# Sample attention: TensorE writes the mean squares on all query rows, the correction runs on 512 columns, GpSimd squares the guess

## The chip, the cores and the metric

The kernel runs on one core of one Trainium2 chip, in one launch. The metric is the device time of that core in microseconds: 2669.09 us before the change, the median of three runs from 2668.96 to 2672.12. A core has TensorE (PE; its weight loads are listed as PEld), VectorE (DVE), ScalarE (ACT), GpSimd (POOL) and SyncE (SP), which here only issues transfers. The five have queues of their own and wait for each other by semaphores.

## The reference

The whole program is one inference step of a two-layer decoder for a prompt group and a sample group. What matters here is the attention of the sample group in layer 1: eight sequences with eight new tokens each, 16 heads in four key groups, head size 64, against 4096 cached tokens that lie in pages of 128. Every key row is normalised by its own root mean square before it meets the query:

```
def rms_norm(x, g):
    y = xf * lax.rsqrt(jnp.mean(xf * xf, axis=-1, keepdims=True) + EPS)
    return (y * g.astype(jnp.float32)).astype(x.dtype)
...
ks = rms_norm(kv[..., 0, :], k_norm[1])        # selected blocks, from the page table
s2 = jnp.einsum('btghd,bgtnrd->bgthnr', q, ks)
s2 = s2 - slopes * dist
p2 = masked_softmax(s2, ok)
o_s = jnp.einsum('bgthnr,bgtnrd->btghd', p2, vs)
...
kw = rms_norm(full_w[:, :, 0], k_norm[2])      # the window branch, the same way
```

A third branch over compressed blocks supplies the importance by which 16 of the blocks of 64 tokens are chosen.

## The kernel before

`sample_attention` works through the cache in chunks of 512 keys (`KEYS`, four pages). A sequence has eight chunks of cache (`NCHK`) and one of window, nine in all (`TURN`), so eight sequences make 72 chunks. The 32 query rows of a key group (4 heads by 8 tokens) stand on 32 partitions, four groups on 128, and a chunk's scores are one tile of 128 by 512. The gain of the key norm is in the queries (`qs`). The root is taken out of the product: raw scores are multiplied afterwards by one over the root mean square of each key, which depends on the key and its group, not on the query row.

For chunk n the steps of the kernel before are, with their lines in it:

- ScalarE squares the keys (L2710, 1024 columns).
- TensorE sums the squares of 64 features (`means`, L2407). It uses 16 matmuls of 128 columns with a shifted column of ones, so that the mean of page a of group g falls on a partition of its own and one tile of 128 by 128 holds all means. Row strip and column strip are chosen by `g ^ 1`, the strips that the scores do not use.
- ScalarE takes ln (L2698) and exp of minus a half of it (L2700), which is a guess of the inverse root, and squares the guess (L2704); all on 128 columns.
- VectorE corrects the guess by one Newton step in two instructions (L2640 and L2643) on 128 columns. The step's factor of minus a half is in the matrix `sel`.
- TensorE copies each corrected root to the 32 rows of its group with four matmuls against `sel` (`spreads`, L2416), and ScalarE takes the result out of PSUM (L2691, 128 by 512).
- TensorE makes the raw scores (`scores`, L2396). VectorE multiplies them by the spread roots (L2629), then adds the distance and block mask and takes the least in a custom instruction (helper `negated`, L2365). The mask of a cache chunk is built by GpSimd (L2667).
- ScalarE takes the exponential (L2724), TensorE turns the tile (`turns`, L2424), VectorE or ScalarE by turns takes it out of PSUM (L2651, L2718), TensorE multiplies by the values (`values`, L2434) and ScalarE keeps the result (L2685).

The order is written by hand. A loop over ticks t runs in each engine's queue; in one tick an engine serves several chunks at different steps, and queues are strictly in order. A tick of TensorE holds `spreads(t-1)`, `means(t+1)`, `scores(t)`, some work for the next or the last sequence (`tensor_side`), `turns(t-2)` and `values(t-3)`. A tick of VectorE holds the two instructions on the scores of chunk t-1, the two corrections for t+1, `vector_side`, and the copy out of PSUM. GpSimd has nothing but masks here. Most tiles have two buffers, by n mod 2; pages come by SyncE into a ring of eight.

Of the kernel before, what the change touches and what calls it, by code (L numbers as in the profile page):

```python
# [26 lines left out]
P = 128  # L27
# [4 lines left out]
HD = 64  # L32
# [125 lines left out]
def host_consts():  # L158
# [42 lines left out]
    a = np.arange(4)[None, :, None]  # L201
    sel = (p[:, None, None] == 32 * (p // 32 ^ 1)[None, None] + a) * -0.5
    one = np.broadcast_to((np.arange(64) == 31) / HD, (P, 64))
    return out, tri, np.concatenate([sel.reshape(P, -1), one, rel[:, 0:64], rel[:, PAST:], step], 1).astype(np.float32)
# [2081 lines left out]
SAW = Map(AT2W.at)  # L2286
for _k in range(SLOTS - 2):
    SAW.put(f"ring{_k}", GROUP * 512)
# [8 lines left out]
for _n, _k in [("sq0", 1024), ("sq1", 1024), ("pt0", KEYS), ("pt1", KEYS), ("rm0", KEYS), ("rm1", KEYS), ("m0", P),  # L2297
               ("m1", P), ("r0", P), ("r1", P)]:
    SAQ.put(_n, _k)
# [6 lines left out]
for _n, _k in [("sel", GROUP * P), ("one", 64), ("rel", 64), ("reln", TS), ("step", PAST // 64), ("s3", 256), ("pct", 256), ("pn", P), ("u", P), ("imp", 72), ("impa", 72),  # L2306
               ("impb", 72), ("bl0", 72), ("bl1", 72)]:
    SAX.put(_n, _k)
assert SAX.at <= ATT["vtok"] + 2048


def sample_attention(c):
# [19 lines left out]
    mean, inv, u = [w[f"m{k}"] for k in range(2)], [w[f"r{k}"] for k in range(2)], w["u"]  # L2332
# [4 lines left out]
    sel, one = c.v(SAX["sel"], GROUP, P), w["one"]  # L2337
# [5 lines left out]
    raw, spread, turn, meansq, out, near, aside = bank[0:2], bank[2], bank[3], bank[4], bank[5], bank[6], bank[7]  # L2343
# [56 lines left out]
    def means(pe, n):  # L2400
        pe.wait_ge(*A.at(seg, f"sq{n}"))
        if n >= 1:
            pe.wait_ge(*V.at(seg, f"u{n - 1}"))
        xx = squares[n % 2]
        for a in range(GROUP):
            for g, pair, r, cols in groups:
                mm = pe.matmul(meansq[32 * (g ^ 1):32 * (g ^ 1) + 32, 0:P], one[r, 31 - a:63 - a], xx[r, a, pair],  # L2407
                               start=a == 0, stop=a == GROUP - 1)
        mm.then_inc(*T.step(f"ms{n}"))

    def spreads(pe, n):
        pe.wait_ge(*V.at(seg, f"r{n}"))
        if n >= 1:
            pe.wait_ge(*A.at(seg, f"spread{n - 1}"))
        for a in range(GROUP):
            mm = pe.matmul(spread[:, P * a:P * (a + 1)], sel[:, a], inv[n % 2], start=True, stop=True)  # L2416
        mm.then_inc(*T.step(f"rb{n}"))
# [176 lines left out]
    with nc.Block() as block:  # L2594
        @block.sync
        def _(sp):
            sp.dma_start(c.v(SAX["sel"], SAX["s3"] - SAX["sel"]), d["spread"]).then_inc(*tables.more())
            sp.wait_ge(*V.at(seg, "zeroed"))
            load_new(sp, 0)
            load_new(sp, 1)  # L2600
            for n in range(last):
                if n % TURN == 4 and n // TURN + 2 < NB:
                    sp.wait_ge(*T.at(seg, f"npv{n // TURN}"))
                    load_new(sp, n // TURN + 2)
                load_chunk(sp, n)

        @block.vector
        def _(v):
# [10 lines left out]
            for k in (1, 2):  # L2619
                v.tensor_scalar(qs[k], qs[0], c.col("knorm", k), None, ALU.mult).then_inc(*V.step("queries"))  # L2620
            v.wait_ge(*tables.all())
            for t, i, k in ticks():
                if 0 <= t - 1 < last:
# [4 lines left out]
                    v.wait_ge(*A.at(seg, f"spread{n}"))  # L2628
                    v.tensor_tensor(x, x, raw[n % 2], ALU.mult).then_inc(*V.step(f"t{n}"))  # L2629
# [25 lines left out]
        def _(g):  # L2655
            G.begin(seg)
            g.wait_ge(*tables.all())
            for n in range(last):
                i, ch = n // TURN, n % TURN
                if ch == NCHK:  # L2660
                    continue
# [3 lines left out]
                if n >= 1:  # L2665
                    g.wait_ge(*A.at(seg, f"spread{n - 1}"))
# [7 lines left out]
        def _(act):  # L2674
# [3 lines left out]
            for t, i, k in ticks():  # L2678
# [7 lines left out]
                if 0 <= t - 1 < last:  # L2686
                    n = t - 1
                    act.wait_ge(*T.at(seg, f"rb{n}"))
                    if n >= 2:
                        act.wait_ge(*T.at(seg, f"turn{n - 2}"))  # L2690
                    act.activation(probs[n % 2], spread, ACT.Copy).then_inc(*A.step(f"spread{n}"))  # L2691
                if 0 <= t + 1 < last:
# [9 lines left out]
                    if n >= 1:  # L2702
                        act.wait_ge(*V.at(seg, f"u{n - 1}"))
                    act.activation(u, r, ACT.Square).then_inc(*A.step(f"rs{n}"))  # L2704
# [25 lines left out]
        def _(pe):  # L2730
# [166 lines left out]
```

## Time and profile before

| | us |
|---|---|
| median of three runs | 2669.09 |
| span of the profiled execution | 2669.6 |
| TensorE busy over the whole span | 2464.9 (92%) |
| VectorE, ScalarE, GpSimd busy | 1342.2, 864.6, 756.4 |
| sample attention, first squares to last result | about 1829 to 2146 |

The span is that of one execution taken by the profiler, on its own 0.5 us above the median. A row of the timeline has the start in us from the beginning of the span, the duration, the engine, the line, the operation, what it writes and reads, how many are merged, and in brackets the idle time of the engine before it and what ended that. L2365 and L268 are helpers, so their rows say little without the tile's shape. TensorE runs at one of two clocks; the profile gives the granted one as a share of full speed.

### The profile page before, as it was taken

The page shows a single profiled execution, that of the slowest core. Times are in us where ns is not written, and L with a number is a line of the kernel's source. Part 1 is how long each engine was busy: PE and PEld are TensorE (multiplying, and loading weights), DVE is VectorE, ACT ScalarE, POOL GpSimd, SP SyncE. Part 2 cuts the span into 40 slices and gives each one's busy share as a digit, 9 for nine tenths or more (in the row PEclk, how much of TensorE's full clock was granted, in tenths as well). Part 3 has the DMA queues.
Part 4 walks back from the last instruction along what each step waited for, and adds up shares of the span by engine and source line. Part 5 has one row for each costly group of instructions (what it writes and reads, how often), then busy time and mean ns, then how long its engine had stood idle before and what let it go on. Part 6 is the DMA issues. An engine that isn't in the chain of part 4 may idle for free. (4 is left out here: it accounts for less than half of the span.)

```text
span 2669.6 us, 61509 instructions
## 1 busy us (share of the span) xinstructions
PE 2464.9 (92%) x25232; PEld 1972.4 (74%) x25232; DVE 1342.2 (50%) x2793; ACT 864.6 (32%) x1975; POOL 756.4 (28%) x452
## 2 busy tenths in 40 slices
PE   5999799986899999989999898998999988999998
PEld 3777699964699999944544385555767767999998
DVE  7216655534477772022233425774777715777700
ACT  2205343313122121110111125765888802212210
POOL 0001000110266765200000003772222204767641
PEclk8999899978899999999999897997999988999999
DMA  2111000011222223151988210005777611222231
GB/s 105 56 63 56 8 4 12 28 72 40 74 71 79 86 74 120 47 228 39 335 316 292 104 48 1 2 2 186 251 254 256 208 62 63 83 81 84 89 102 61
DMA packets 109441, 276.47 MB, mean 104 GB/s; under 512 B 13657, under 2 KB 14554, under 8 KB 107290
## 3 DMA queue, kind: packets, MB, share of 16 engines
q1 hardware_dynamic: 109210, 273.19, 29.5%
q8 instruction: 170, 2.79, 0.4%
q14 instruction: 61, 0.50, 0.1%
HBM read 264.42 MB, written 16.97 MB: 105 GB/s over the span
## 5 line engine op out<-in xcount | busy, mean ns | idle before, releaser
L299 PE MATMUL ps<-parts 128*128 128x288 f32 x6144 | 818.4, 295 | 4.6 <-POOL parts L268 4.6
L299 PEld LDWEIGHTS ps<-parts 128*128 128x128 f32 x6144 | 817.3, 188 | 5.6 <-POOL parts L268 5.6
L268 POOL TENSOR_TENSOR parts<-kept,parts 128x1024 fp32r<-128x1024 f32 (+1 forms) x120 | 320.3, 2670 | 118.1 <-ACT parts L263 110.9
L273 POOL TENSOR_TENSOR parts<-kept 128x1024 fp32r<-128x1024 f32 (+1 forms) x92 | 190.5, 2071 | 399.5 <-DMA kept<-in_wall 205.8
L2192 POOL TENSOR_SCALAR mix<-mix 128x128 f32<-128x128 f32 (+3 forms) x128 | 136.4, 1084 | 561.8 <-DVE mix L2166 561.8
L1601 PE MATMUL ps<-mix,kept 128*128 128x512 f32 (+1 forms) x544 | 227.9, 577 | 2.9 <-DMA mix<-in_cmp_pool 2.9
L1601 PEld LDWEIGHTS ps<-mix,kept 128*128 128x128 f32 x544 | 100.6, 192 | 123.6 <-issue 119.7
L1540 DVE TENSOR_TENSOR kept<-kept,ps 128x576 f32<-128x576 f32 x16 | 12.1, 756 | 251.1 <-PE ps L299 251.1
L2667 POOL TENSOR_TENSOR mix<-mix 128x512 f32<-128x512 f32 x64 | 67.0, 1046 | 249.6 <-ACT mix L2691 195.8
L682 PE MATMUL ps<-mix 128*128 128x288 f32 x512 | 126.4, 410 | 2.7 <-DVE mix L487 2.4
L682 PEld LDWEIGHTS ps<-mix 128*128 128x128 f32 x512 | 98.2, 192 | 30.9 <-DVE mix L487 2.8
L1453 ACT ACTIVATE kept<-kept 128x576 f32<-128x576 f32 x44 | 30.3, 688 | 275.0 <-DVE kept L1526 275.0
L1514 DVE TENSOR_SCALAR kept<-kept 128x512 f32<-128x512 f32 x44 | 69.0, 1568 | 85.9 <-ACT kept L1450 85.5
L263 ACT ACTIVATE parts<-kept 128x1408 fp32r<-128x1408 f32 (+1 forms) x44 | 49.6, 1128 | 192.7 <-PE ps L299 140.0
L1760 PE MATMUL ps<-mix,kept 128*128 128x512 f32 (+1 forms) x240 | 106.5, 604 | 5.3 <-DVE kept L1818 5.3
L1613 DVE COPY mix<-ps 64x256 f32<-64x256 f32 (+1 forms) x68 | 24.6, 401 | 158.6 <-PE ps L1601 158.0
L1004 ACT ACTIVATE mix<-ps 64x128 f32<-64x128 f32 (+4 forms) x180 | 58.5, 351 | 135.3 <-DVE mix L970 36.8
L1760 PEld LDWEIGHTS ps<-mix,kept 128*128 128x128 f32 (+1 forms) x240 | 43.5, 183 | 65.5 <-issue 59.0
L1870 ACT ACTIVATE kept<-ps 64x256 f32<-64x256 f32 (+1 forms) x68 | 21.6, 367 | 210.0 <-PE ps L1601 209.6
L1526 DVE SCALAR_TENSOR_TENSOR kept<-kept 128x64 f32<-128x64 f32 x88 | 86.8, 986 | 0.0
L2416 PE MATMUL ps<-mix 128*128 128x128 f32 x576 | 84.7, 291 | 0.0
L2407 PE MATMUL ps<-mix 64*32 64x128 f32 x2304 | 80.2, 277 | 2.1 <-ACT mix L2710 2.1
(454 smaller groups left out, 4710.0 us busy)
## 6 DMA issues: line engine op xcount, KB each, us to landing
mix<-in_cmp_pool SPq DMA_DIRECT2D x256, 256.0 KB, 5.0
mix<-in_slc_pool SPq DMA_DIRECT2D x192, 256.0 KB, 3.5
kept<-in_wall SPq DMA_DIRECT2D x88, 512.0 KB, 3.2
mix<-in_wall SPq DMA_DIRECT2D x48, 512.0 KB, 3.2
kept<-in_wdown SPq DMA_DIRECT2D x32, 704.0 KB, 4.0
kept<-in_slc_pool SPq DMA_DIRECT2D x64, 256.0 KB, 3.5
out_s_win<-in_state_win SPq DMA_DIRECT2D x1, 8064.0 KB
mix<-in_wkv SPq DMA_DIRECT2D x8, 768.0 KB, 9.4
```

The lines of the kernel that those rows point to most:

```text
L268: return e.tensor_tensor(low.bitcast(F32R), whole, high, ALU.subtract)
L273: e.tensor_tensor(high.bitcast(F32R), whole, c.c("one").to_broadcast([P, whole.shape[1]]), ALU.mult).then_inc(*steps.step())
L299: mm = pe.matmul(out, l[:, f, :].bitcast(F32R), m[:, first + f, a:b].bitcast(F32R), start=first + f == 0 and k == 0, stop=last and f == n ...
L682: mm = pe.matmul(c.ps[z % 2][:, o:o + b - a], ring[z % 2][:, k], xis[n][:, k, a:b], start=k == 0, stop=k == FT - 1)
L1514: v.tensor_scalar(out, gp[k][:, 0:SEQ], convw(0, m), convb(m), ALU.mult, ALU.add).then_inc(*V.step())
L1526: v.scalar_tensor_tensor(out=gs, in0=sam(gp[k], tap, TS), scalar=convw(tap, m), in1=gs, op0=ALU.mult, op1=ALU.add).then_inc(*V.step(f"conv ...
L1601: mm = pe.matmul(o[:, 512 * k:512 * k + 4 * n], w[:, k, j], x, start=j == 0, stop=j == 7)
L1760: mm = pe.matmul(bank[n % 7][0:m, :], x[:, f, t * P:t * P + m], wkv[:, f, br, :], start=f == 0, stop=f == FT - 1)
L2192: g.tensor_scalar(x, x, fac[n % 2][:, par, 0:1], None, ALU.mult).then_inc(*G.step(f"scaled{n}"))
L2407: mm = pe.matmul(meansq[32 * (g ^ 1):32 * (g ^ 1) + 32, 0:P], one[r, 31 - a:63 - a], xx[r, a, pair], start=a == 0, stop=a == GROUP - 1)
L2416: mm = pe.matmul(spread[:, P * a:P * (a + 1)], sel[:, a], inv[n % 2], start=True, stop=True)
L2667: g.tensor_tensor(masks[n % 2].rearrange("p (a n) -> p a n", n=64), rel.unsqueeze(1).to_broadcast([P, 8, 64]), blocks[i % 2][:, 8 * ch:8 * ...
```

## The change

The means leave TensorE already on the query rows. Four matmuls with a 64 by 32 block of 1/64 and 512 moving columns write the mean of each key on all 32 rows of its group, and `spreads` with its matrix goes, as does ScalarE's copy. Logarithm and exponential run on 128 by 512, and the two instructions of the correction as well. The square of the guess moves from ScalarE to GpSimd. The factor of minus a half goes into the queries. The correction of chunk t is now done in tick t, not a tick ahead. The means have two PSUM banks, the one used before and that of `spread`.

```diff
         xx = squares[n % 2]
-        for a in range(GROUP):
-            for g, pair, r, cols in groups:
-                mm = pe.matmul(meansq[32 * (g ^ 1):32 * (g ^ 1) + 32, 0:P], one[r, 31 - a:63 - a], xx[r, a, pair],
-                               start=a == 0, stop=a == GROUP - 1)
+        for g, pair, r, cols in groups:
+            mm = pe.matmul(meansq[n % 2][cols, :].rearrange("p (a n) -> p a n", a=GROUP), one[r], xx[r, :, pair],
+                           start=True, stop=True)
         mm.then_inc(*T.step(f"ms{n}"))
-
-    def spreads(pe, n):
...
-            mm = pe.matmul(spread[:, P * a:P * (a + 1)], sel[:, a], inv[n % 2], start=True, stop=True)
...
-                    v.wait_ge(*A.at(seg, f"spread{n}"))
-                    v.tensor_tensor(x, x, raw[n % 2], ALU.mult).then_inc(*V.step(f"t{n}"))
+                    if n >= 2:
+                        v.wait_ge(*T.at(seg, f"turn{n - 2}"))
+                    v.wait_ge(*V.at(seg, f"r{n}"))
+                    v.tensor_tensor(x, inv[n % 2], raw[n % 2], ALU.mult).then_inc(*V.step(f"t{n}"))
...
-                if 0 <= t + 1 < last:
-                    n = t + 1
-                    m, r = mean[n % 2], inv[n % 2]
-                    v.wait_ge(*A.at(seg, f"rs{n}"))
-                    v.scalar_tensor_tensor(out=m, in0=meansq[:, 0:P], scalar=EPS, in1=u, op0=ALU.add,
+                if 0 <= t < last:
+                    n = t
+                    m, r = error[n % 2], inv[n % 2]
+                    v.wait_ge(*G.at(seg, f"square{n}"))
+                    v.scalar_tensor_tensor(out=m, in0=meansq[n % 2], scalar=EPS, in1=m, op0=ALU.add,
                                            op1=ALU.mult).then_inc(*V.step(f"u{n}"))
...
-            for n in range(last):
-                i, ch = n // TURN, n % TURN
-                if ch == NCHK:
+            for t in range(-1, last):
+                n = t + 1
+                if n < last:
+                    g.wait_ge(*A.at(seg, f"root{n}"))
+                    if n >= 2:
+                        g.wait_ge(*V.at(seg, f"r{n - 2}"))
+                    g.tensor_tensor(error[n % 2], inv[n % 2], inv[n % 2], ALU.mult).then_inc(*G.step(f"square{n}"))
+                n, i, ch = t, t // TURN, t % TURN
+                if t < 0 or ch == NCHK:
                     continue
...
-                if n >= 1:
-                    g.wait_ge(*A.at(seg, f"spread{n - 1}"))
                 g.tensor_tensor(masks[n % 2].rearrange("p (a n) -> p a n", n=64),
...
-                if 0 <= t - 1 < last:
-                    n = t - 1
-                    act.wait_ge(*T.at(seg, f"rb{n}"))
-                    if n >= 2:
-                        act.wait_ge(*T.at(seg, f"turn{n - 2}"))
-                    act.activation(probs[n % 2], spread, ACT.Copy).then_inc(*A.step(f"spread{n}"))
...
-                        act.wait_ge(*T.at(seg, f"rb{n - 2}"))
-                    act.activation(r, meansq[:, 0:P], ACT.Ln, bias=c.c("eps")).then_inc(*A.step())
+                        act.wait_ge(*V.at(seg, f"t{n - 2}"))
+                    act.activation(r, meansq[n % 2], ACT.Ln, bias=c.c("eps")).then_inc(*A.step())
                     act.wait_ge(*A.own())
-                    act.activation(r, r, ACT.Exp, scale=-0.5).then_inc(*A.step())
-                    act.wait_ge(*A.own())
-                    if n >= 1:
-                        act.wait_ge(*V.at(seg, f"u{n - 1}"))
-                    act.activation(u, r, ACT.Square).then_inc(*A.step(f"rs{n}"))
+                    act.activation(r, r, ACT.Exp, scale=-0.5).then_inc(*A.step(f"root{n}"))
...
-                if 0 <= t - 1 < last:
-                    spreads(pe, t - 1)
```

GpSimd's queue in this stage, first before, then with the change. L2667 of the kernel before is the mask; with the change L2657 is the square of the guess and L2664 the mask (`mix` and `kept` are regions of on-chip memory).

```order
101 L2192 TENSOR_SCALAR mix<-mix 128x384 x4
102 L2192 TENSOR_SCALAR mix<-mix 128x512 x4
103 L2181 UNCONDITIONAL_BRANCH
104 L2654 UNCONDITIONAL_BRANCH
105 L2667 TENSOR_TENSOR mix<-mix 128x512 x64
106 L2594 UNCONDITIONAL_BRANCH
```

```order
104 L2647 UNCONDITIONAL_BRANCH
105 L2657 TENSOR_TENSOR kept<-mix 128x512
106 L2657 TENSOR_TENSOR mix<-kept 128x512
107 L2664 TENSOR_TENSOR mix<-mix 128x512
108 L2657 TENSOR_TENSOR kept<-mix 128x512
```

The 64 masks stood alone; now a square for the next chunk stands ahead of each mask, and 72 squares are added in all.

VectorE's queue from the scores of one chunk to those of the next, before and with the change. L2629 (now L2622) multiplies the raw scores, L2365 is the custom instruction and its read-out, L2640 and L2643 (now L2633 and L2636) are the two halves of the correction, and the rest is the work for another sequence.

```order
1498 L2629 TENSOR_TENSOR mix<-mix,ps 128x512
1499 L2365 ISA mix<-mix 128x512
1500 L2365 ISA mix 128x1
1501 L2640 SCALAR_TENSOR_TENSOR mix<-ps,mix 128x128
1502 L2643 SCALAR_TENSOR_TENSOR mix<-mix 128x128
1503 L2533 TENSOR_REDUCE mix<-ps 128x64
```

```order
1496 L2622 TENSOR_TENSOR mix<-mix,ps 128x512
1497 L2365 ISA mix<-mix 128x512
1498 L2365 ISA mix 128x1
1499 L2633 SCALAR_TENSOR_TENSOR mix<-ps,mix 128x512
1500 L2636 SCALAR_TENSOR_TENSOR kept<-mix,kept 128x512
1501 L2524 TENSOR_REDUCE mix<-ps 128x64
```

The sequence of kinds is the same; the two instructions of the correction have four times the columns, and they now serve the chunk that is multiplied in the next tick.

## Rows read from the trace of the kernel before

**Rows 1.** The page's first line.

```profile
span 2669.6 us, 61509 instructions
```

**Rows 2.** Stretches: length, busy us (instructions) by engine, clock, DMA share, GB/s.

```profile
core 0: us, PE busy (x) PEld busy (x) DVE busy (x) ACT busy (x) POOL busy (x), PEclk, DMA share, GB/s
1845.00:2125.00 280.00, 275.98 (x5979) 197.60 (x5961) 208.62 (x610) 249.34 (x648) 63.41 (x61) 1.00 0.76 246
```

**Rows 3.** Waits, 1845 to 2125: waiter, releaser, total us, times, longest.

```profile
DVE mix L2629 <- ACT mix L2691: 52.7, 43, 2.5
ACT mix L2698 <- PE ps L2407: 16.4, 39, 1.3
```

**Rows 4.** Timeline of one chunk's interval on TensorE, and its neighbours.

```profile
1967.56 1.16 PE L2416 MATMUL ps<-mix 128*128 128x128 f32 x8
...
1968.65 0.75 PE L2407 MATMUL ps<-mix 64*32 64x128 f32 x20
...
1969.14 0.64 PE L2396 MATMUL ps<-kept,mix 64*32 64x512 f32 x4
...
1969.40 0.57 ACT L2691 ACTIVATE mix<-ps 128x512 f32<-128x512 f32 x1
1969.60 0.61 PE L2396 MATMUL ps<-kept,mix 64*32 64x512 f32 x4
...
1970.08 0.69 DVE L2629 TENSOR_TENSOR mix<-mix,ps 128x512 f32<-128x512 f32 x1 [0.69 <-ACT mix L2691]
...
1970.14 0.66 PE L2424 MATMUL ps<-kept,mix 128*128 128x128 f32 x4
1970.14 1.04 POOL L2667 TENSOR_TENSOR mix<-mix 128x512 f32<-128x512 f32 x1 [3.03 <-ACT mix L2691]
...
1970.91 0.82 DVE L2365 CUSTOM_DVE_ANT_0 mix<-mix 128x512 f32<-128x512 f32 x1
1971.31 0.19 PEld L2416 LDWEIGHTS ps<-mix 128*128 128x128 f32 x1
```

**Rows 5.** Groups, 1845 to 2125, ScalarE: count, busy us, mean ns, idle before.

```profile
L2710 ACT ACTIVATE mix<-mix 128x1024 f32<-128x1024 f32 x51 | 53.4, 1047 | 0.0
...
L2691 ACT ACTIVATE mix<-ps 128x512 f32<-128x512 f32 x67 | 39.6, 590 | 6.5 <-PE ps L2416 5.9
L2698 ACT ACTIVATE mix<-ps,kept 128x128 f32<-128x128 f32 x68 | 25.0, 367 | 16.9 <-PE ps L2407 16.4
L2700 ACT ACTIVATE mix<-mix 128x128 f32<-128x128 f32 x68 | 21.2, 311 | 2.2
L2704 ACT ACTIVATE mix<-mix 128x128 f32<-128x128 f32 x68 | 21.1, 310 | 2.1
```

**Rows 6.** Groups, 1845 to 2125, VectorE.

```profile
L2365 DVE CUSTOM_DVE_ANT_0 mix<-mix 128x512 f32<-128x512 f32 x61 | 48.6, 797 | 8.8
L2629 DVE TENSOR_TENSOR mix<-mix,ps 128x512 f32<-128x512 f32 x68 | 46.8, 688 | 56.2 <-ACT mix L2691 52.7 <-PE ps L2396 1.8 <-PE ps L2407 0.8
...
L2643 DVE SCALAR_TENSOR_TENSOR mix<-mix 128x128 f32<-128x128 f32 x68 | 19.9, 293 | 2.4
L2640 DVE SCALAR_TENSOR_TENSOR mix<-ps,mix 128x128 f32<-128x128 f32 x68 | 19.2, 282 | 0.6 <-ACT mix L2704 0.6
```

**Rows 7.** Timeline, first MLP: VectorE and GpSimd, both with two SBUF operands.

```profile
718.47 2.40 POOL L273 TENSOR_TENSOR parts<-kept 128x1024 fp32r<-128x1024 f32 x1
...
719.77 1.72 DVE L268 TENSOR_TENSOR parts<-kept,parts 128x576 fp32r<-128x576 f32 x1
...
720.95 2.78 POOL L268 TENSOR_TENSOR parts<-kept,parts 128x1024 fp32r<-128x1024 f32 x1
...
738.24 0.75 DVE L1524 SCALAR_TENSOR_TENSOR kept<-kept 128x512 f32<-128x512 f32 x1 [0.15 <-DVE kept L1520]
```

**Rows 8.** Timeline: a custom instruction with GpSimd idle.

```profile
1975.28 0.69 DVE L2365 CUSTOM_DVE_ANT_0 mix<-mix 128x512 f32<-128x512 f32 x1
```

**Rows 9.** Stretches after the last chunk's means; columns as in Rows 2.

```profile
2131.00:2141.00 10.00, 7.61 (x178) 5.45 (x174) 7.39 (x19) 5.32 (x14) 0.00 (x0) 1.00 0.01 2
2141.00:2154.80 13.80, 4.60 (x40) 3.11 (x32) 4.24 (x13) 0.60 (x3) 0.00 (x0) 0.51 0.21 77
```

More of the change, by code:

```diff
@@ L200, in host_consts @@
     step = c["srow"] * (np.arange(PAST // 64)[None] * 64).astype(np.float32)
[L201 to L204, printed above, removed]
+    one = np.full((P, 32), 1.0 / HD)
+    return out, tri, np.concatenate([one, rel[:, 0:64], rel[:, PAST:], step], 1).astype(np.float32)
 class Core:
@@ L2286 @@
 SAW = Map(AT2W.at)
+SPARE = MEM["x"] + 2 * GROUP * 512
 for _k in range(SLOTS - 2):
@@ L2296 @@
 SAQ = Map(AT2["q"])
-for _n, _k in [("sq0", 1024), ("sq1", 1024), ("pt0", KEYS), ("pt1", KEYS), ("rm0", KEYS), ("rm1", KEYS), ("m0", P),
-               ("m1", P), ("r0", P), ("r1", P)]:
+for _n, _k in [("sq0", 1024), ("sq1", 1024), ("pt0", KEYS), ("pt1", KEYS), ("rm0", KEYS), ("rm1", KEYS), ("e1", KEYS)]:
     SAQ.put(_n, _k)
@@ L2305 @@
 SAX = Map(ATT["vtok"])
-for _n, _k in [("sel", GROUP * P), ("one", 64), ("rel", 64), ("reln", TS), ("step", PAST // 64), ("s3", 256), ("pct", 256), ("pn", P), ("u", P), ("imp", 72), ("impa", 72),
-               ("impb", 72), ("bl0", 72), ("bl1", 72)]:
+for _n, _k in [("one", 32), ("rel", 64), ("reln", TS), ("step", PAST // 64), ("s3", 256), ("pct", 256), ("pn", P),
+               ("imp", 72), ("impa", 72), ("impb", 72), ("bl0", 72), ("bl1", 72), ("r0", KEYS)]:
     SAX.put(_n, _k)
 assert SAX.at <= ATT["vtok"] + 2048
+SAX.of["e0"] = (MEM["rs"], KEYS)
+SAX.of["r1"] = (SPARE, KEYS)
 def sample_attention(c):
@@ L2331, in sample_attention @@
     masks = [w[f"rm{k}"] for k in range(2)]
-    mean, inv, u = [w[f"m{k}"] for k in range(2)], [w[f"r{k}"] for k in range(2)], w["u"]
+    inv, error = [w[f"r{k}"] for k in range(2)], [w[f"e{k}"] for k in range(2)]
     oc = [c.v(SAW[f"oc{k}"], PIECES, HD) for k in range(2)]
@@ L2336, in sample_attention @@
     qs = [c.v(SAQS[f"qs{k}"], 2, NB, 32) for k in range(3)]
-    sel, one = c.v(SAX["sel"], GROUP, P), w["one"]
+    one = w["one"]
     s3, pct, pn, n16, oa = w["s3"], c.v(SAX["pct"], 2, P), w["pn"], w["n16"], w["oa"]
@@ L2342, in sample_attention @@
     bank = [c.ps[k // 2][:, 512 * (k % 2):512 * (k % 2 + 1)] for k in range(8)]
-    raw, spread, turn, meansq, out, near, aside = bank[0:2], bank[2], bank[3], bank[4], bank[5], bank[6], bank[7]
+    raw, meansq, turn, out, near, aside = bank[0:2], [bank[2], bank[4]], bank[3], bank[5], bank[6], bank[7]
     rows = [slice(0, HD), slice(HD, P)]
@@ L2401, in means @@
         pe.wait_ge(*A.at(seg, f"sq{n}"))
-        if n >= 1:
-            pe.wait_ge(*V.at(seg, f"u{n - 1}"))
+        if n >= 2:
+            pe.wait_ge(*V.at(seg, f"u{n - 2}"))
         xx = squares[n % 2]
-        for a in range(GROUP):
-            for g, pair, r, cols in groups:
-                mm = pe.matmul(meansq[32 * (g ^ 1):32 * (g ^ 1) + 32, 0:P], one[r, 31 - a:63 - a], xx[r, a, pair],
-                               start=a == 0, stop=a == GROUP - 1)
+        for g, pair, r, cols in groups:
+            mm = pe.matmul(meansq[n % 2][cols, :].rearrange("p (a n) -> p a n", a=GROUP), one[r], xx[r, :, pair],
+                           start=True, stop=True)
         mm.then_inc(*T.step(f"ms{n}"))
-    def spreads(pe, n):
-        pe.wait_ge(*V.at(seg, f"r{n}"))
-        if n >= 1:
-            pe.wait_ge(*A.at(seg, f"spread{n - 1}"))
-        for a in range(GROUP):
-            mm = pe.matmul(spread[:, P * a:P * (a + 1)], sel[:, a], inv[n % 2], start=True, stop=True)
-        mm.then_inc(*T.step(f"rb{n}"))
     def turns(pe, n):
@@ L2596, in _ @@
         def _(sp):
-            sp.dma_start(c.v(SAX["sel"], SAX["s3"] - SAX["sel"]), d["spread"]).then_inc(*tables.more())
+            sp.dma_start(c.v(SAX["one"], SAX["s3"] - SAX["one"]), d["spread"]).then_inc(*tables.more())
             sp.wait_ge(*V.at(seg, "zeroed"))
@@ L2619, in _ @@
             for k in (1, 2):
-                v.tensor_scalar(qs[k], qs[0], c.col("knorm", k), None, ALU.mult).then_inc(*V.step("queries"))
+                v.tensor_scalar(qs[k], qs[0], c.col("knorm", k), -0.5, ALU.mult, ALU.mult).then_inc(*V.step("queries"))
             v.wait_ge(*tables.all())
@@ L2664, in _ @@
                     g.wait_ge(*V.at(seg, f"n{n - 2}"))
-                if n >= 1:
-                    g.wait_ge(*A.at(seg, f"spread{n - 1}"))
                 g.tensor_tensor(masks[n % 2].rearrange("p (a n) -> p a n", n=64),
```

2 lines of the change are left out of this document (1 added, 1 removed).

## The prediction

> **What bounds the kernel now.** I read the first line of the page [rows 1], the stretches [rows 2], the waits [rows 3], one chunk in the timeline [rows 4], and the groups of ScalarE and VectorE [rows 5, 6]. The stage's steady part is 1845 to 2125 us. Of its 280 us TensorE is busy 275.98 at the full clock, VectorE 208.62, ScalarE 249.34 and GpSimd 63.41 [rows 2]. ScalarE has 68 logarithms (L2698) in it [rows 5], so a chunk takes 280/68 = 4.12 us. TensorE never waits: the others wait for it, ScalarE for the means (16.4 us) and VectorE for the spread roots (52.7 us), which come through TensorE and ScalarE [rows 3]. A chunk without side work takes TensorE 3.75 us, from the spreading at 1967.56 to the next at 1971.31 [rows 4]; the remaining 275.98 − 68 × 3.75 = 21 us are side work.
>
> **TensorE: 45 us go.** The spreading takes 1968.65 − 1967.56 = 1.09 us and goes whole. The means are issued from 1968.65, and the scores begin at 1969.14, before the means are through: the two use different strips of the array, so means cost 0.49 us of the queue. Four matmuls of 512 columns start 0.46 us after the four before them (1969.14, 1969.60) [rows 4], so the new means, two passes of four, cost 0.92. They stand in the very strips of the scores and can't run beside them. Net 0.43 − 1.09 = −0.66 us a chunk: TensorE needs 276 − 45 = 231 of 280 us and is no longer the bound.
>
> **ScalarE: 18 us go.** The copy (590 ns) and the square (310) leave. Widening from 128 to 512 columns costs by the slope between 128 and 1024 columns, (1047 − 310)/896 × 384 = 0.32 us each for logarithm and exponential (367 and 311 now) [rows 5]. That is −0.27 us a chunk, 231 us in the end; off the path.
>
> **VectorE: 59 us come, and it has room for 56.** The first half of the correction reads PSUM; at 512 columns I take 688 ns of L2629, which has the same operands, in place of 282. The second half reads two operands in SBUF; L1524, the same operation of 512 columns, took 0.75 us alone [rows 7], in place of 293 ns [rows 6]; if it is like L2629 it is 0.69, 4 us less in all. So 68 × (0.406 + 0.457) = 59 us are added to 208.6, 267.6 us of work. Of today's 280 − 208.6 = 71.4 us without work, 56.2 stand before L2629 [rows 6] and are mostly the wait for the spread roots, which goes. The other 15 are short stops between instructions that need each other (8.8 before the custom instruction alone) and stay. The sum is 282.8. In it are 61 × (797 − 690) ns = 6.5 us which the custom instruction loses to GpSimd today: alone it takes 0.69 [rows 8]. Without that VectorE's floor is 276.3 us, by itself 3.7 us under today's 280. What decides is what it then loses to GpSimd.
>
> **GpSimd: doubled, and VectorE waits behind it.** In the interval shown GpSimd's mask runs from 1970.14 to 1971.18; the custom instruction, issued at 1970.91, ends at 1971.73, 0.55 after GpSimd's end instead of 0.69 after its issue [rows 4]. So a VectorE instruction with two SBUF operands does not go on until GpSimd's ends; only its first 0.14 us are hidden. It works both ways: L268 of VectorE, issued at 719.77 during a GpSimd instruction that ended at 720.87, ended at 721.49, and GpSimd's next, issued at 720.95, took 2.78 us against 2.40 [rows 7]. They alternate. L2629, with one operand in PSUM, ran at 1970.08 beside the mask in its usual 0.69 [rows 4]; so the multiplication and the first half of the correction lose nothing.
>
> GpSimd gets 68 squares beside 61 masks. A square is not in the trace; I take the mask's 1.04, the same form. Then GpSimd holds 134 us of about 305, a share of 0.44. Per chunk two VectorE instructions can meet it, the custom one and the second half of the correction, 136 in all. One that arrives at a random moment of a 1.04 us instruction waits on average 0.9²/(2 × 1.04) = 0.39 us. That is 136 × 0.44 × 0.39 = 23 us. Its bounds are 0 (they never meet) and 136 × 0.90 = 122 us (each arrives just behind a start). I take 23, since nothing ties the phases.
>
> The Trainium skill (SBUF — State Buffer, "Who interferes with whom") calls this an exclusive lock: whoever issues first holds the shared ports for its whole instruction and the other blocks fully. By its letter nothing of the blocked instruction would be hidden, half of 1.04 us would be lost at each meeting, and the term would be 136 × 0.44 × 0.52 = 31 us; the row with 0.55 after GpSimd's end speaks for the smaller one.
>
> **A new wait.** GpSimd's mask stands behind the square, and the square behind the exponential. From the multiplication of chunk n−1, which frees the buffer of the roots, the chain is: L2629 0.69, handover 0.11 (1969.97 to 1970.08), logarithm 0.69, exponential 0.63, handover to GpSimd 0.17 (1969.97 to 1970.14), square 1.04, mask 1.04, handover 0.11, in all 4.48 us. The custom instruction that needs this mask stands one interval and 0.83 us (1970.08 to 1970.91) behind that multiplication [rows 4]. So the interval can't be under 3.65 us, and each time VectorE holds GpSimd up by its 0.55 us, or a wait of the like, it comes nearer: 4.2 with one, 4.75 with two. In some chunks VectorE will wait for the mask. Between 0 and 0.6 us a chunk, I take 0.12, 8 us in all.
>
> **Sum.** 276.3 + 23 + 8 = 307 us in place of 280, +27. At the two ends the path of a single chunk loses the spreading, the copy and the square on ScalarE (1.16 + 0.59 + 0.31) and gains 1.04 on GpSimd, 0.86 on VectorE, 0.64 on ScalarE: +0.5, about 1 us in all. The smaller table of constants is on nobody's path by more than tenths. 2669.6 + 28 = 2697.6 for the profiled execution, which lies 0.5 above the median: 2697 us.
>
> **Rivals.**
>
> *TensorE's clock falls; slower still.* TensorE would be busy some 3.09 + 0.31 of 4.5 us, 0.76. From 2131 to 2141 it was busy 7.61 of 10 us and kept the full clock; behind that, busy 4.60 of 13.8, it had 0.51 [rows 9]. Ticks with the long VectorE work of a sequence's end lie between. At half speed a chunk would need 2 × 3.4 = 6.8 us on TensorE. If a fifth of the 305 us ran so, 61 us would hold 9 chunks in place of 13.5, and 4.5 × 4.5 = 20 us more would come: 2717 (a tenth 2707, two fifths 2737). For it speaks that intervals will be uneven, against it the first of the two rows. [...]
>
> *No change.* VectorE and GpSimd fall into step, so that they hardly meet. Then VectorE's floor of 276.3 stands: −3.7 + 1, 2666 us. For it speaks that the order is fixed and repeats every nine chunks, against it that GpSimd starts when ScalarE is done, not when VectorE pauses.
>
> *Faster.* VectorE takes its stops of 15 us while it waits for the port anyway, and the second half of the correction takes 0.69: 276.3 − 4 − 8 = 264, that is −15, 2654 us. It decides from the point where the loss at the port is under 0.10 us a chunk, what the custom instruction alone loses today with half as much on GpSimd. Against it stands just that.
>
> **How the numbers follow.** A difference of 0.2%, 5 us, is what a measurement of this kernel tells from none. My forecast, VectorE bound and held by GpSimd, has 0.66; the clock 0.14; no change 0.10; faster 0.10. Slower is 0.80, the same 0.10, faster 0.10. The forecast's own range is 2676 to 2720, the port term between 5 and 46 us. The range of 8 in 10 takes in no change below and two fifths at half clock above: 2666 to 2737.
>
> **What would show it.** In the trace after: VectorE without long waits in the steady part, with about 268 us of work stretched by the port, the custom instruction and L2636 with means well over 0.69 and 0.75; L2633 and L2622 at 0.69; GpSimd's two lines at 1.04 or more and often held up; TensorE waiting before the means about 0.7 us a chunk; an interval near 4.5 us. If L2636 and the custom instruction stay under 0.80 the port term was wrong; if the granted clock is under 0.95 in the stage, the first rival has come; if ScalarE or TensorE never waits, the bound did not move.

## The result, and the profile after

| | us |
|---|---|
| before, median of 4 runs beside it | 2669.03 (2667.86 to 2672.12) |
| with the change, median of 4 runs | 2713.71 (2708.6 to 2717.88) |
| ratio, 95% interval | 1.0158 [1.0137, 1.0178] |
| predicted | 2697, range 2666 to 2737 |

Slower by 1.6%, some 45 us. The page's first line of the kernel after, and then its stretches; the first of them is the stretch of [rows 2].

```profile
span 2710.4 us, 56689 instructions
```

```profile
core 0: us, PE busy (x) PEld busy (x) DVE busy (x) ACT busy (x) POOL busy (x), PEclk, DMA share, GB/s
1845.00:2125.00 280.00, 213.20 (x3381) 94.26 (x3380) 255.15 (x556) 211.49 (x461) 147.48 (x114) 0.97 0.69 224
2021.00:2026.30 5.30, 3.14 (x52) 1.32 (x52) 5.05 (x11) 3.05 (x8) 2.31 (x3) 1.00 0.69 226
2026.30:2029.70 3.40, 2.91 (x16) 0.58 (x16) 3.05 (x11) 2.39 (x8) 2.12 (x2) 0.51 0.77 253
2169.70:2193.60 23.90, 11.61 (x117) 8.33 (x118) 7.93 (x25) 2.24 (x8) 0.00 (x0) 0.50 0.13 45
```

TensorE is at 213 of 280 us where it had 276; VectorE rose from 209 to 255, with only 60 chunks in the stretch instead of 68, and GpSimd from 63 to 147. How much longer the stage is, the first and the last exponential of its 72 chunks tell. One line of each kernel, before and after (duration least, median, greatest; then first and last start):

```profile
L2724 ACT ACTIVATE mix<-mix x72: 706/712/726, 1847.6 to 2138.3; 128x512 f32<-128x512 f32 x72
```

```profile
L2711 ACT ACTIVATE mix<-mix x72: 702/710/722, 1847.3 to 2173.2; 128x512 f32<-128x512 f32 x72
```

That is 290.7 us before and 325.9 after, +35.2. I call this the stage's length below. Of the longer span, 2710.4 − 2669.6 = 40.8 us, the other 5.6 lie outside it.

The waits after, as [rows 3] (1845 to 2125 us):

```profile
PEld ps L2406 <- ACT mix L2697: 67.4, 53, 2.9
POOL mix L2657 <- DVE kept L2633: 53.8, 19, 3.4
...
ACT kept L2689 <- DVE mix L2622: 38.2, 20, 2.7
...
DVE mix L2365 <- POOL mix L2664: 10.2, 15, 1.1
```

TensorE, ScalarE and GpSimd now wait, and the chains lead to VectorE, whose only long wait is for the mask. The groups of VectorE, as [rows 6], and of GpSimd, same stretch:

```profile
L2365 DVE CUSTOM_DVE_ANT_0 mix<-mix 128x512 f32<-128x512 f32 x55 | 38.2, 694 | 15.9 <-POOL mix L2664 10.2
L2636 DVE SCALAR_TENSOR_TENSOR kept<-mix,kept 128x512 f32<-128x512 f32 x30 | 24.1, 805 | 1.0
L2636 DVE SCALAR_TENSOR_TENSOR mix<-kept,mix 128x512 f32<-128x512 f32 x30 | 23.1, 770 | 1.0
L2633 DVE SCALAR_TENSOR_TENSOR kept<-ps,kept 128x512 f32<-128x512 f32 x30 | 20.7, 688 | 0.0
...
L2572 DVE TENSOR_TENSOR mix<-mix 128x768 f32<-128x768 f32 x6 | 10.1, 1678 | 0.2
L2519 DVE SCALAR_TENSOR_TENSOR mix<-mix 128x255 f32<-128x255 f32 x7 | 8.0, 1146 | 0.2
L2578 DVE TENSOR_REDUCE mix<-mix 128x64 f32<-128x768 f32 x5 | 7.6, 1521 | 0.2
L2516 DVE TENSOR_SCALAR mix<-mix 128x255 f32<-128x255 f32 x7 | 6.6, 938 | 0.2
...
L2555 DVE TENSOR_TENSOR mix<-mix 128x11 f32<-128x11 f32 x6 | 6.0, 1008 | 0.0
L2544 DVE TENSOR_SCALAR mix<-mix 128x65 f32<-128x65 f32 x7 | 5.2, 739 | 0.2
...
L2664 POOL TENSOR_TENSOR mix<-mix 128x512 f32<-128x512 f32 x54 | 65.3, 1208 | 0.0
L2657 POOL TENSOR_TENSOR mix<-kept 128x512 f32<-128x512 f32 x30 | 42.9, 1432 | 73.4 <-DVE kept L2633 53.8 <-ACT kept L2691 19.5
```

The custom instruction, 797 ns in [rows 6], is back at 694, so it is no longer stretched. The second half of the correction (L2636) takes some 0.1 us longer than alone, the squares 0.4 longer than their 1.04. What I had not looked at is the work for the other sequences, which runs behind the correction: an instruction of 11 columns (L2555) takes 1.01 us. The timeline shows how they meet:

```profile
1908.51 0.69 DVE L2636 SCALAR_TENSOR_TENSOR kept<-mix,kept 128x512 f32<-128x512 f32 x1
1908.55 1.56 POOL L2657 TENSOR_TENSOR kept<-mix 128x512 f32<-128x512 f32 x1 [2.46 <-DVE mix L2633]
1909.24 1.68 DVE L2572 TENSOR_TENSOR mix<-mix 128x768 f32<-128x768 f32 x1
...
1910.07 1.75 POOL L2664 TENSOR_TENSOR mix<-mix 128x512 f32<-128x512 f32 x1
...
1978.28 1.04 POOL L2657 TENSOR_TENSOR mix<-kept 128x512 f32<-128x512 f32 x1 [0.95 <-ACT kept L2691]
1978.70 1.17 DVE L2636 SCALAR_TENSOR_TENSOR mix<-kept,mix 128x512 f32<-128x512 f32 x1
...
1980.97 0.68 DVE L2622 TENSOR_TENSOR mix<-mix,ps 128x512 f32<-128x512 f32 x1
...
1981.74 0.69 ACT L2689 ACTIVATE mix<-ps,kept 128x512 f32<-128x512 f32 x1 [1.14 <-PE ps L2415]
1981.79 0.69 DVE L2365 CUSTOM_DVE_ANT_0 mix<-mix 128x512 f32<-128x512 f32 x1
...
1982.41 0.69 DVE L2633 SCALAR_TENSOR_TENSOR mix<-ps,mix 128x512 f32<-128x512 f32 x1
1982.46 0.63 ACT L2691 ACTIVATE mix<-mix 128x512 f32<-128x512 f32 x1
...
1983.13 0.69 DVE L2636 SCALAR_TENSOR_TENSOR kept<-mix,kept 128x512 f32<-128x512 f32 x1
1983.17 1.55 POOL L2657 TENSOR_TENSOR kept<-mix 128x512 f32<-128x512 f32 x1 [2.40 <-DVE mix L2633]
```

The last seven rows are the usual case. The multiplication (L2622) ends at 1981.65, frees the buffer of the roots and so starts the logarithm at 1981.74. (The bracket of that row names L2415, for which the logarithm does not wait in the code; the waits above name L2622.) From there ScalarE's logarithm and exponential take until 1983.09, and VectorE's custom instruction and first half until 1983.10. So the second half is issued 0.04 us ahead of GpSimd's square, and the square is the one held up. An instruction with two SBUF inputs directly behind it then meets the square's rest, as L2572 does at 1909.24 and the 11 columns of L2555 at 1904.10; others of the side work, a few short instructions further on, meet the square or, like L2544 at 1862.33, the mask behind it. The mask starts as much later as the square is held up, some 0.5 us. Where the square is first (1978.28), the second half pays: it ends at 1979.87, 0.55 after the square's end.

### The profile page after: what moved, and what is told of

Read it like the earlier page. It is cut to its first block and busy times, and to the rows that moved or that the text cites. A ratio compares the mean times of both kernels' runs of the same rounds, so it can differ in the third digit from the quotient of the medians.

```text
span 2710.4 us, 56689 instructions
## 1 busy us (share of the span) xinstructions
PE 2425.5 (89%) x22928; PEld 1876.1 (69%) x22928; DVE 1421.7 (52%) x2793; ACT 851.7 (31%) x1831; POOL 865.0 (32%) x524
## 5 line engine op out<-in xcount | busy, mean ns | idle before, releaser
L2406 PE MATMUL ps<-mix 64*32 64x512 f32 x576 | 82.1, 640 | 68.3 <-ACT mix L2697 56.1
L546 POOL TENSOR_TENSOR mix<-mix 128x576 f32<-128x576 f32 x6 | 9.9, 1646 | 243.7 <-ACT mix L569 243.7
L1263 DVE TENSOR_TENSOR kept<-kept,ps 128x576 f32 x16 | 12.1, 756 | 127.6 <-PE ps L1242 127.6
```

The source lines that it names most:

```text
L2406: mm = pe.matmul(meansq[n % 2][cols, :].rearrange("p (a n) -> p a n", a=GROUP), one[r], xx[r, :, pair], start=True, stop=True)
```

## The experiments

All were run beside the kernel before, whose median there was 2671.9 to 2672.3. The changed kernel itself, run again beside the last three, has 2711.10; all differences below are to that. "Stage" is the length defined above, from the same line of each trace. It is that of one profiled execution, whose time lies up to 6.3 us off the median in the table (square on ScalarE, 2703.0), in part through what comes ahead of the stage: the first exponential starts between 1846.0 and 1853.7.

| kernel | us | ratio to before [95%] | stage, us |
|---|---|---|---|
| changed kernel again | 2711.10 | 1.0143 [1.0126, 1.016] | 325.3 |
| second half of the correction left out | 2672.56 | 0.9998 [0.9987, 1.001] | 284.0 |
| error kept in PSUM | 2688.55 | 1.0060 [1.0043, 1.0078] | 304.0 |
| mask ahead of square | 2708.55 | 1.0131 [1.01, 1.0162] | 323.7 |
| square on ScalarE | 2696.67 | 1.0086 [1.006, 1.0112] | 313.3 |
| means twice | 2722.44 | 1.0186 [1.0169, 1.0203] | 335.5 |
| all copies on ScalarE | 2701.57 | 1.0113 [1.0096, 1.013] | 316.5 |
| error and scores in PSUM, copies on ScalarE | 2676.59 | 1.0021 [1.0006, 1.0037] | 291.4 |
| the same and mask first | 2668.53 | 0.9990 [0.998, 0.9999] | 285.2 |
| neither square nor mask | 2669.45 | 0.9995 [0.9985, 1.0005] | 286.8 |
| no square | 2691.96 | 1.0073 [1.0056, 1.009] | 306.8 |
| no mask | 2684.66 | 1.0050 [1.0033, 1.0066] | 300.3 |

**Second half left out.**

```diff
...
-                    v.scalar_tensor_tensor(out=r, in0=m, scalar=3.0, in1=r, op0=ALU.subtract,
-                                           op1=ALU.mult).then_inc(*V.step(f"r{n}"))
...
```

> The changed kernel without L2636, the second half of the correction (VectorE, 128 by 512): the multiplication takes the uncorrected guess, so the attention of the sample group is computed with wrong roots and scale; all else is as changed. Theory A (VectorE's queue sets the interval: its work, and its blocking by GpSimd at the SBUF ports): L2636 costs 810 ns in 72 chunks, 58 us; until another limit comes in near 3.9 us a chunk about 50 to 55 us go, 2714 to about 2660. Theory B (the chain multiplication, logarithm, exponential, square, mask, custom instruction sets the interval): L2636 isn't in it, under 12 us go, 2702 or more. Theory C (falls of TensorE's clock): nothing, or slower by more idle time.

Measured: 38.5 us less, fewer than the 50 to 55 of theory A and far more than the 12 of theory B. VectorE's queue matters, but the run doesn't part its work from GpSimd's hold on it: with this instruction both go. And VectorE is no longer full:

```profile
1845.00:2125.00 280.00, 237.26 (x3868) 107.21 (x3864) 223.77 (x553) 238.61 (x519) 139.54 (x131) 0.99 0.77 252
```

It has 56 us without work there; the longest wait is the custom instruction's for the mask, 24.3 us of it. So the 284.0 us of this stage are not VectorE's floor; by these waits the mask is the next limit.

**The error kept in PSUM.** The first half writes its result back over the means, so the second half reads one operand from PSUM.

```diff
...
-                    v.scalar_tensor_tensor(out=m, in0=meansq[n % 2], scalar=EPS, in1=m, op0=ALU.add,
+                    v.scalar_tensor_tensor(out=meansq[n % 2], in0=meansq[n % 2], scalar=EPS, in1=m, op0=ALU.add,
...
-                    v.scalar_tensor_tensor(out=r, in0=m, scalar=3.0, in1=r, op0=ALU.subtract,
+                    v.scalar_tensor_tensor(out=r, in0=meansq[n % 2], scalar=3.0, in1=r, op0=ALU.subtract,
```

> The changed kernel, but the first half of the correction writes back into the PSUM bank it read, so that the second half has one operand in PSUM and one in SBUF. Same number and size of instructions. Theory A: the second half no longer meets GpSimd at the ports; it falls from 810 to 690 ns (8 us), and GpSimd's square, no longer held up by it, from 1390 towards 1040 ns, so masks come earlier: 15 to 22 us less, 2692 to 2699. Rival D (VectorE's larger work alone, 59 us, is the whole cost; the ports don't matter): no change, 2711 to 2717.

```profile
L2636 DVE SCALAR_TENSOR_TENSOR kept<-ps,kept 128x512 f32<-128x512 f32 x32 | 22.2, 693 | 1.1
...
L2664 POOL TENSOR_TENSOR mix<-mix 128x512 f32<-128x512 f32 x58 | 65.6, 1130 | 0.0
L2657 POOL TENSOR_TENSOR kept<-mix 128x512 f32<-128x512 f32 x32 | 33.6, 1050 | 70.1 <-ACT mix L2691 37.8 <-DVE ps L2633 32.3
```

Measured: 22.6 us less, a little more than theory A's 15 to 22; D, by which the ports don't matter, falls. The same work in the same order: the place of one operand differs, and the means that take the bank next wait for the second half in place of the first. Second half and square no longer touch each other (693 ns, 1.05 us), so the square ends sooner, and with it what it holds up.

**Mask ahead of square** (in GpSimd's loop the mask of chunk n is issued before the square of n+1).

```diff
+                    g.tensor_tensor(masks[n % 2].rearrange("p (a n) -> p a n", n=64),
...
                     g.tensor_tensor(error[n % 2], inv[n % 2], inv[n % 2], ALU.mult).then_inc(*G.step(f"square{n}"))
...
-                g.tensor_tensor(masks[n % 2].rearrange("p (a n) -> p a n", n=64),
```

> The changed kernel with GpSimd's two instructions of a chunk in the other order: the mask of chunk t, then the square for t+1. Same work everywhere. Theory A: the custom instruction's wait for the mask (12.3 us in 320) goes and GpSimd's two instructions no longer stand back to back: 10 to 17 us less, about 2700. Theory B: the chain loses 1.04 us in each chunk, 40 us or more go, 2670. Rival D: no change.

Measured: 2.6 us less, and the intervals of the two kernels overlap, so no difference is shown. Theory A's 10 to 17 us did not come. The wait did go (the custom instruction's idle time fell from 15.9 to 7.9 us), yet the instruction now meets the mask and takes 787 ns where it took 694, 5.1 us more in the stretch:

```profile
L2365 DVE CUSTOM_DVE_ANT_0 mix<-mix 128x512 f32<-128x512 f32 x55 | 43.3, 787 | 7.9
```

Most of a wait at GpSimd's semaphore became a longer instruction.

**Square on ScalarE**, as in the kernel before, but 512 columns wide.

```diff
-                    g.tensor_tensor(error[n % 2], inv[n % 2], inv[n % 2], ALU.mult).then_inc(*G.step(f"square{n}"))
...
+                    act.activation(error[n % 2], r, ACT.Square).then_inc(*A.step(f"square{n}"))
```

> The changed kernel with the square of the guess back on ScalarE, at 512 columns; GpSimd has masks only, as before the change. VectorE's instructions are unchanged. Theory A: what VectorE loses to GpSimd at the ports and to the mask (some 0.4 us a chunk) mostly goes, but ScalarE gets 0.63 us a chunk and the guess comes to VectorE no sooner than its place there: 15 to 28 us less, 2686 to 2699. Rival D: no change or slower, since ScalarE gets 45 us. If GpSimd's port is the whole of the slowdown, it comes down to 2675 or less.

Measured: 14.4 us less, just under theory A's 15 to 28. GpSimd has half the work, but L2636 now takes 1.05 us on average (1046 and 1057 ns in its two groups), more than with the square there; the reason stands under "No square" below.

**Means twice** (TensorE computes the means a second time, so that it has fewer gaps).

```diff
-        for g, pair, r, cols in groups:
+        for g, pair, r, cols in groups * 2:
```

> The changed kernel with the four matmuls of the means issued twice into the same bank, so that TensorE's wait before the means is filled with some 0.9 us of work a chunk. Theory A: TensorE still has room (3.59 of 4.68 us busy); the falls of its clock inside the stage (five of 3.4 us in the changed kernel's trace) become fewer, which is worth at most 2 or 3 us, and the means come 0.9 us later: between 3 us less and 10 us more, 2711 to 2724. Theory C (TensorE's clock is what costs): 10 to 20 us less.

```profile
1845.00:2125.00 280.00, 252.47 (x3748) 106.40 (x3741) 239.21 (x534) 205.84 (x445) 129.15 (x110) 1.00 0.66 218
```

Measured: 11.3 us more, with the granted clock at 1.00 over the 280 us where it had been 0.97, so theory C is not borne out. The run is no clean test, since the means also come later. But the changed kernel has only five stretches of 3.4 us at half clock in its 280 us: 17 us, in which TensorE at half speed lost at most 8.5 us of work, while it stood idle for 67. And its second profile (the last experiment) has the clock at 0.96 with a stage no longer, 325.3.

**All copies on ScalarE** (the tile that TensorE has turned is taken out of PSUM by ScalarE in every chunk, not in every second; VectorE's copies go, and a wait on its own queue is added to its side work).

```diff
...
-                if 0 <= t - 2 < last and t % 2 == 0:
+                if 0 <= t - 2 < last:
...
```

> The changed kernel, but ScalarE takes all turned tiles out of PSUM; before and with the change VectorE takes every second. VectorE loses 36 copies of 0.69 us, 25 us, and ScalarE gets them. Theory A: VectorE's queue sets the interval, so 12 to 20 us go, about 2697 (not 25, since the chain through the mask takes over in some chunks). Theory B (the chain alone): the copies aren't in it, no change or 3 us more. Rival D in its other form (all engines are evenly loaded): ScalarE's 18 us more show.

Measured: 9.5 us less, under theory A's 12 to 20, for 29 × 685 ns = 20 us of VectorE's copies in the 280 us. Part of the rest is lost again at the second half, which takes 859 and 873 ns, and in the wait for the mask, 13.3 us where it was 10.2.

**Error and scores in PSUM, copies on ScalarE**; then **the same and mask first**. The multiplication too writes back into PSUM, so that the custom instruction has one operand there.

```diff
...
-                    v.tensor_tensor(x, inv[n % 2], raw[n % 2], ALU.mult).then_inc(*V.step(f"t{n}"))
+                    v.tensor_tensor(raw[n % 2], inv[n % 2], raw[n % 2], ALU.mult).then_inc(*V.step(f"t{n}"))
...
```

> Error and multiplied scores stay in PSUM, so that neither the second half of the correction nor the custom instruction has two operands in SBUF, and ScalarE takes all copies. Theory A: VectorE's work falls to about 3.65 us a chunk and its losses to GpSimd to those of the side work; the interval is then the chain's, 3.9 to 4.2 us, against 4.18 of the kernel before: 2655 to 2675. If the interval stays at 4.35, where the second experiment left it, VectorE was not the bound any more.

> As the kernel with error and scores in PSUM and all copies on ScalarE, and with the mask ahead of the square in GpSimd's queue, which takes the 1.04 us of the mask out of the chain. Theory A with the chain as next limit: 3.75 to 4.05 us a chunk, 2645 to 2665, under the kernel before. If the order of mask and square matters as little as in the third experiment: as the kernel without it, within 5 us.

Measured: 34.5 and 42.6 us less; 2676.59 lies 1.6 us above theory A's range, 2668.53 3.5 above. With neither of the two 512-column instructions reading two operands from SBUF, mask first is worth 8 us, where it showed nothing alone. The last is level with the kernel before (0.9990, 3.7 us under it, less than can be told with certainty). No version with the square on GpSimd came out clearly ahead of the kernel before.

**Neither square nor mask on GpSimd; no square; no mask.** These three measure the terms themselves. Without the square the first half takes the guess in its place, without the mask every chunk takes the window's mask; VectorE's instructions keep their number and size.

```diff
...
-                    g.tensor_tensor(error[n % 2], inv[n % 2], inv[n % 2], ALU.mult).then_inc(*G.step(f"square{n}"))
...
-                g.tensor_tensor(masks[n % 2].rearrange("p (a n) -> p a n", n=64),
-                                rel.unsqueeze(1).to_broadcast([P, 8, 64]),
...
```

> GpSimd's square and its mask are both left out: the first half of the correction takes the guess itself in place of its square and every chunk gets the window's fixed mask, so roots and scores are wrong; the work of VectorE, ScalarE and TensorE is the same. This leaves the prediction's floor alone. Theory A (VectorE's own work is some 4.06 us a chunk, 276.3/68, and the rest of the 4.675 us is the port and the wait for the mask): interval 4.06 to 4.2, 72 x 0.5 to 0.6 = 36 to 44 us less than with the change, 2670 to 2680. Rival B (VectorE's own work and its waits on itself make the 4.675, GpSimd costs next to nothing): interval 4.5 or more, 2700 and above.

> Only the square on GpSimd is left out (the first half of the correction takes the guess itself in place of its square, so roots are wrong); the mask stays, and nothing but free buffers holds it back. By the port (A1: loss in proportion to GpSimd's busy time) the interval is half way, 4.06 + 11/68 to 4.4, 20 to 32 us less than with the change, 2682 to 2694. By the chain (A2: what counts is that the mask comes late behind exponential and square) the interval is that of the kernel without both, about 4.1 to 4.2. By B it stays at 4.5 or more.

> Only the masks on GpSimd are left out (every chunk gets the window's fixed mask, so scores are wrong); the square stays in the way between the exponential and the correction. By A1 (port) the same as without the square, 4.2 to 4.4 us a chunk, 2682 to 2694, with the second half of the correction and the side work still stretched in some chunks. By A2 (late mask) as without both, 4.1 to 4.2 us. By B 4.5 or more.

Without either, the stretch 1845 to 2125 us and VectorE's groups in it:

```profile
1845.00:2125.00 280.00, 235.39 (x3886) 105.97 (x3878) 257.68 (x621) 240.57 (x523) 0.00 (x0) 1.00 0.73 247
```

```profile
L2365 DVE CUSTOM_DVE_ANT_0 mix<-mix,kept 128x512 f32<-128x512 f32 x69 | 47.8, 693 | 9.2
L2636 DVE SCALAR_TENSOR_TENSOR kept<-mix,kept 128x512 f32<-128x512 f32 x35 | 24.3, 694 | 1.2
...
L2572 DVE TENSOR_TENSOR mix<-mix 128x768 f32<-128x768 f32 x7 | 6.7, 959 | 0.2
L2519 DVE SCALAR_TENSOR_TENSOR mix<-mix 128x255 f32<-128x255 f32 x7 | 3.0, 424 | 0.2
...
L2578 DVE TENSOR_REDUCE mix<-mix 128x64 f32<-128x768 f32 x6 | 9.1, 1508 | 0.2
...
L2516 DVE TENSOR_SCALAR mix<-mix 128x255 f32<-128x255 f32 x7 | 2.5, 353 | 0.2
...
L2544 DVE TENSOR_SCALAR mix<-mix 128x65 f32<-128x65 f32 x7 | 1.4, 197 | 0.2
L2555 DVE TENSOR_TENSOR mix<-mix 128x11 f32<-128x11 f32 x7 | 1.2, 164 | 0.0
```

The stage has 286.8 us. GpSimd's two instructions are worth 325.9 − 286.8 = 39.1 us of it and 41.6 us of the kernel's time; the whole change costs 39.0 beside the same kernel before. The same VectorE instructions are all there, with VectorE busy 92%, so theory B falls. The run takes away the meetings at the ports and the later start of correction and mask together; the groups part them below. Leaving out the square alone gives 19.1 us of the stage, the mask alone 25.6: the sum, 44.7, is close to the 39.1 of both. A2 falls, since neither alone reaches 286.8, and both times lie where A1 has them, though not for A1's reason, a loss in proportion to GpSimd's busy time, as the rows show.

The second half's group and the timeline without the square:

```profile
L2636 DVE SCALAR_TENSOR_TENSOR kept<-mix,kept 128x512 f32<-128x512 f32 x33 | 34.6, 1049 | 1.1
```

```profile
1969.32 1.04 POOL L2658 TENSOR_TENSOR mix<-mix 128x512 f32<-128x512 f32 x1 [2.86 <-DVE mix L2365]
...
1969.82 1.09 DVE L2636 SCALAR_TENSOR_TENSOR mix<-kept,mix 128x512 f32<-128x512 f32 x1
...
1973.45 0.69 DVE L2633 SCALAR_TENSOR_TENSOR mix<-ps,kept 128x512 f32<-128x512 f32 x1
...
1973.68 1.04 POOL L2658 TENSOR_TENSOR mix<-mix 128x512 f32<-128x512 f32 x1 [3.31 <-DVE mix L2365]
...
1974.17 1.10 DVE L2636 SCALAR_TENSOR_TENSOR kept<-mix,kept 128x512 f32<-128x512 f32 x1
```

The custom instruction frees the mask's buffer, the mask starts 0.5 us ahead of the second half, and the second half pays (1049 ns on average). That is a fixed phase again, only with the other one in front. The same holds with the square on ScalarE. Without the mask it is the other way round: the second half has 694 and 692 ns in its two groups, while L2572 and L2555 behind it still take 1.68 and 1.01 us.

**The changed kernel again.**

> The changed kernel itself once more, beside the kernel before, for what lies behind the stage: the first profile had 5.9 us more there than the kernel before, 1.1 of it at half clock behind the last chunk and 3.1 in the last MLP. If these belong to the change they come again (5 to 7 us more than before); if they are spread between runs, the rest after the last exponential is within 2 us of the kernel before. Time 2710 to 2716 either way.

Measured: 2711.10, the stage 325.3. Behind the last exponential it has 2709.7 − 2173.9 = 535.8 us, against 2669.6 − 2138.3 = 531.3 before and 2710.4 − 2173.2 = 537.2 in the first profile. So 4.5 us come again, and 1.4 don't.

## Why the prediction was right, and where not

The forecast of a slower kernel, bound by VectorE and held by GpSimd, came true, and 2713.71 lies in its range. The size of the loss came near for other reasons than those given.

*VectorE's floor.* Predicted 276.3 us for 68 chunks in place of 280, −3.7. Without GpSimd's work the stage is 286.8 in place of 290.7: −3.9. The sum was right, its parts less so. Of the 286.8/71 = 4.04 us from chunk to chunk VectorE works 3.72 and stops 0.32 without GpSimd's work (257.68 and 22.3 of 280 us); the prediction had 261.1/68 = 3.84 and 0.22. About half of the work that was too much is the second half, taken at 0.75 us and measured at 0.69, as its own remark allowed. That the two errors cancel is luck. That the added work fits into the wait for the spread roots holds [rows 3, 6].

*TensorE, ScalarE off the path.* Right: 213 and 211 of 280 us, both waiting. At 325.9/71 = 4.59 us from chunk to chunk that is 238 and 236 us for 68 chunks, where 231 had been forecast for each.

*Port and new wait.* Predicted 23 + 8 = 31 us for 68 chunks, which is 32 for the 71 intervals of the stage; measured 39.1. This is the term that was mis-sized, and its inside was wrong in a way that partly cancelled. In the 280 us of the profile after:

- The custom instruction: 694 ns against 693 without GpSimd, nothing. I had given it half of 23 us.
- The second half: 30 × (805 − 694) + 30 × (770 − 692) ns = 5.7 us. The other half was to be its.
- The side work, against the same instructions without GpSimd's work: 6 × 719 (L2572) + 7 × 722 (L2519) + 7 × 585 (L2516) + 7 × 542 (L2544) + 6 × 844 ns (L2555) = 22 us. I had nothing for it. "Per chunk two VectorE instructions can meet it" is the step that failed: others that stand behind the correction can too, and pay the most.
- The custom instruction's idle time: 15.9 − 55 × (9.2/69) = 8.6 us more than without GpSimd, mostly the wait for the mask. In the stage of 325.9 us that is 10; I had 8, a value picked between 0 and 0.6 us a chunk.

That makes 36.6 us in 280, or 43 in the stage, against 39.1 measured. VectorE's other stops shrank meanwhile: 280 − 255.15 − 15.9 = 8.95 us, where the 280 − 257.68 − 9.2 = 13.1 of the run without GpSimd's work are 11.5 for as many chunks; in the stage that takes back 3 us. That 23 us for the port stood as near as it did is luck: it was charged to two instructions that lost 0 and 6 us, and the largest loss was not in it. And "nothing ties the phases" was false: logarithm, exponential and square leave from the same multiplication as VectorE's next three instructions and run beside them at the same pace. The rival "No change" had the falling into step right, but in step they meet. At least half of the squares start just behind a second half, and the median square takes 1.55 us for that reason, while the median second half keeps its 0.69:

```profile
L2657 POOL TENSOR_TENSOR kept<-mix x36: 1042/1550/1557, 1837.0 to 2159.9; 128x512 f32<-128x512 f32 x36
...
L2636 DVE SCALAR_TENSOR_TENSOR kept<-mix,kept x36: 693/694/1439, 1846.5 to 2169.2; 128x512 f32<-128x512 f32 x36
```

I had said that the port term would be wrong if L2636 and the custom instruction stayed under 0.80. They do (694 ns, and 788 as the mean of L2636's two groups). So by its own sign the term was wrong in what it counted; that GpSimd costs about as much was not. One row was also misread: 2.78 us of L268 on GpSimd was set against 2.40 of another line, L273, where L268 itself takes 2.34 (at 711.88). That VectorE holds GpSimd up as well stands, by the squares above.

The Trainium skill (SBUF — State Buffer, "Who interferes with whom") has a list that I should have gone through for the side work too: an instruction with two inputs in SBUF contends with GpSimd's reads, one with a scalar can in some modes with a single input, and a reduction doesn't. The rows agree: L2555, L2572 and L2519 are held, so are the scalar forms L2516 (938 ns against 353) and L2544 (739 against 197), and the reduction L2578, which in its tick stands right behind the second half as L2572 does in its own, is not (1521 ns against 1508).

*The ends.* Predicted +1, measured +5.6 in the first profile. The stretch at the 1.2 GHz level behind the last chunk is 10 us longer (23.9 against 13.8 in [rows 9]), with TensorE busy 11.61 − 4.60 = 7 us more in it; at the full clock it would need half of that, so the low clock costs at most 3.5 us there. Where the time lies, the traces show. From the last exponential to the first product of the last MLP (2249.8 before, 2287.5 and 2288.3 in the two profiles of the changed kernel) it is 111.5 us before and 114.3 and 114.4 after; without GpSimd's work it is 113.2. So 2.8 us come again, most of them without GpSimd's work too; which step they belong to was not tried. From there to the end it is 419.8 before, 422.9 and 421.4 after, and 421.4 and 419.9 without both and without the mask. The change does not touch this part, and its 1.6 to 3.1 us are not shown to be of the change.

*The clock.* The rival's beginning did come: single stretches of 3.4 us at half clock within the stage, as the one from 2026.3. But TensorE had 67 us of room, and the stage was no shorter with more clock or less (1.00 with the means twice, 0.96 in the second profile).

## What to carry to other kernels

Before work goes to GpSimd, list every VectorE instruction that can run beside it, not those of the chain alone, and see which have two operands in SBUF or are scalar forms; here a result put back into PSUM took 22 us of the loss away with no instruction added. Two engines that leave from the same event can meet at the same place in most rounds, as they did here, and a mean over random arrivals is then a poor estimate; lay their durations beside each other instead. And a wait taken away in front of a shared port can come back as a longer instruction, so such edits are worth trying together as well as alone.

## What the runs showed of the hardware

- In these rows VectorE and GpSimd, each with two SBUF inputs, take turns in the order of issue, even 0.04 us apart: L2636 at 1908.51 kept its 0.69, the square at 1908.55 took 1.56, and L2572 at 1909.24 took 1.68 where it needs 0.96.
- The price of a meeting has little to do with the size of the one that waits: 11 columns paid 844 ns, 768 columns 719. It follows what is left of the other: L2572 was issued 0.87 us before the square's end (1910.11) and lost 0.72, L2636 at 1978.70 0.62 before the square's end (1979.32) and lost 0.48.
- Short stretches at the 1.2 GHz level came in a steady stage in which TensorE was busy 213 of 280 us: from 2026.3 to 2029.7, after 5.3 us in which it was busy 3.14, the granted clock was 0.51. With TensorE busy 252 of 280 us the granted clock of the stretch was 1.00.
